# Expert-group order, capacities and positions in 24 VectorE operations at six places instead of about 40 at four

### What does this kernel compute?

```python
def hier_moe(h, w_rg, b_rg, w_re, b_re, w_gate, w_up, w_down):
    hf = h.astype(f32)
    p_grp = softmax(hf @ w_rg + b_rg)                 # 4 groups
    grp = argmax(p_grp)                               # top-1 group of each token
    p_sel = take_along_axis(p_grp, grp)
    le = take_along_axis(einsum('bsd,gde->bsge', hf, w_re) + b_re, grp)
    top_v, top_i = top_k(le, 2)                       # top-2 experts inside it
    wts = p_sel * softmax(top_v)
    comb = scatter of wts to 16 experts
    act = silu(h @ w_gate) * (h @ w_up)               # each expert: 2048 -> 512
    return einsum('bsef,efd->bsd', act * comb, w_down)
# after it: x += ..., and a final rms_norm(x, g_final)
```

### What was edited?

The groups are found by one key (8 times the count, plus a rank), with its minimum, maximum and sum, and all three one-hot rows come from one comparison; positions and first experts are computed for the three passes at once. The work stands after units 18, 21, 25, 38, 46 and 52 instead of 20, 22, 24 and 30. `link` makes VectorE wait for the operation just issued; some operations now go without it. Work that only the later passes need (`fold_ready`, the general repeat's positions, `order_ready`) comes last.

```diff
--- before.py
+++ after.py
@@ -204,7 +204,9 @@
         logits = sb("logits", [P, TB, 20])
         rounds = sb("rounds", [P, 1], I32)
         order_i = sb("order_i", [P, 3], I32)
-        order_f = sb("order_f", [P, 8, 4])
+        order_f = sb("order_f", [P, 6, 4])
+        order_e = sb("order_e", [P, 2, 3, 3])
+        order_p = sb("order_p", [P, 3, TB, 3])
         bank = ctx.enter_context(nc.psum_tensor("bank", [P, 8, N], F32))
 
 
@@ -1204,59 +1206,56 @@
                 V.tensor_scalar(perm[:, b], slots[:], posi[:, 0, b:b + 1], None, ALU.is_equal
                                 ).then_inc(S["perm_ready" if b else "perm_0"], 1)
 
-            count, small, large, mean_, cap, rank_at = (order_f[:, n] for n in range(6))
-            seen = order_f[:, 6]
+            count, key, found, cap, seen = (order_f[:, n] for n in range(5))
+            chosen, base = order_e[:, 0], order_e[:, 1]
             three = slice(1, GROUPS)
-
-            def one_hot(dst, vals, m, op, at):
-
-                link(V.tensor_reduce(m, vals, AX, op))
-                link(V.tensor_scalar(dst, vals, m, None, ALU.is_equal))
-                link(V.tensor_tensor(dst, dst, rank[:, 0, 0:3], ALU.mult))
-                link(V.tensor_reduce(at, dst, AX, ALU.max))
-                link(V.tensor_scalar(dst, dst, at, None, ALU.is_equal))
-
-            def order_small():
-
-                link(V.memset(posi[:, 8], -1.0))
+            WIDE = next(p for p in range(1, GROUPS) if KINDS[p] == 3)
+
+            def order_keys():
+
                 dve.wait_ge(S["pos_mm"], 3)
                 link(V.tensor_copy(count, bank[:, 7, 64:68]))
-                V.tensor_tensor(ones[:, 0:HALF], ident[:, 0:HALF], ident[:, HALF:P], ALU.add
-                                ).then_inc(S["fold_ready"], 1)
-                one_hot(small[:, three], count[:, three], stat[:, 40:41], ALU.min, rank_at[:, 0:1])
-
-            def order_large():
-
-                link(V.scalar_tensor_tensor(seen[:, three], small[:, three], -4.0 * L, count[:, three],
-                                            ALU.mult, ALU.add))
-                one_hot(large[:, three], seen[:, three], stat[:, 40:41], ALU.max, rank_at[:, 1:2])
-                link(V.tensor_tensor(seen[:, three], small[:, three], large[:, three], ALU.add))
-                link(V.tensor_scalar(mean_[:, three], seen[:, three], -1.0, 1.0, ALU.mult, ALU.add))
-                link(V.tensor_tensor(rank_at[:, 2:3], rank_at[:, 0:1], rank_at[:, 1:2], ALU.add))
-                link(V.tensor_scalar(rank_at[:, 2:3], rank_at[:, 2:3], -1.0, 9.0, ALU.mult, ALU.add))
+                link(V.scalar_tensor_tensor(key[:, 0:3], count[:, three], 8.0, rank[:, 0, three], ALU.mult, ALU.add))
+                V.tensor_reduce(found[:, 0:1], key[:, 0:3], AX, ALU.min)
+                V.tensor_reduce(found[:, 1:2], key[:, 0:3], AX, ALU.max)
+                link(V.tensor_reduce(found[:, 3:4], key[:, 0:3], AX, ALU.add))
+
+            def order_groups():
+
+                link(V.scalar_tensor_tensor(found[:, 2:3], found[:, 3:4], found[:, 0:1], found[:, 1:2],
+                                            ALU.subtract, ALU.subtract))
+                link(V.tensor_tensor(chosen, key[:, 0:3].unsqueeze(1).to_broadcast([P, 3, 3]),
+                                     found[:, 0:3].unsqueeze(2).to_broadcast([P, 3, 3]), ALU.is_equal))
+
+            def order_positions():
+
+                link(V.tensor_tensor(order_p[:], pos[:, :, three].unsqueeze(1).to_broadcast([P, 3, TB, 3]),
+                                     chosen.unsqueeze(2).to_broadcast([P, 3, TB, 3]), ALU.mult))
+                link(V.tensor_reduce(posi[:, 1:4], order_p[:], AX, ALU.add))
+                link(V.tensor_scalar(posi[:, 1:4], posi[:, 1:4], 1.0, None, ALU.subtract))
+
+            def order_experts():
+
+                link(V.tensor_tensor(base, chosen, rank[:, 0, three].unsqueeze(1).to_broadcast([P, 3, 3]), ALU.mult))
+                link(V.tensor_reduce(found[:, 0:3], base, AX, ALU.add))
+                link(V.tensor_scalar(found[:, 0:3], found[:, 0:3], -1.0 * PER, 4.0 * PER, ALU.mult, ALU.add))
+                link(V.tensor_copy(order_i[:], found[:, 0:3]))
 
             def order_caps():
 
-                link(V.tensor_scalar(seen[:, 0:3], rank_at[:, 0:3], -1.0 * PER, 5.0 * PER, ALU.mult, ALU.add))
-                link(V.tensor_copy(order_i[:], seen[:, 0:3]))
-                link(V.memset(cap, 1.0 * CAP))
-                for p, chosen in ((1, small), (2, large), (3, mean_)):
-                    if KINDS[p] == 2:
-                        link(V.scalar_tensor_tensor(cap[:, three], chosen[:, three], -1.0 * HALF, cap[:, three],
-                                                    ALU.mult, ALU.add))
+                V.memset(cap[:, 0:1], 1.0 * CAP)
+                link(V.tensor_scalar(cap[:, three], chosen[:, WIDE - 1], 1.0 * (CAP - HALF), 1.0 * HALF,
+                                     ALU.mult, ALU.add))
                 link(V.tensor_tensor(seen, count, cap, ALU.subtract))
                 link(V.tensor_reduce(stat[:, 40:41], seen, AX, ALU.max))
                 link(V.tensor_scalar(stat[:, 41:42], stat[:, 40:41], 0.5, None, ALU.is_gt))
                 link(V.tensor_copy(rounds[:], stat[:, 41:42]))
 
-            def order_positions():
-
-                picked = oh[:, 10, :, 0:3]
-                for p, chosen in ((1, small), (2, large), (3, mean_)):
-                    link(V.tensor_tensor(picked, pos[:, :, three],
-                                         chosen[:, three].unsqueeze(1).to_broadcast([P, TB, 3]), ALU.mult))
-                    link(V.tensor_reduce(oh[:, 11, 0, 0:TB], picked, AX, ALU.add))
-                    link(V.tensor_scalar(posi[:, p], oh[:, 11, 0, 0:TB], 1.0, None, ALU.subtract))
+            def order_general():
+
+                V.tensor_tensor(ones[:, 0:HALF], ident[:, 0:HALF], ident[:, HALF:P], ALU.add
+                                ).then_inc(S["fold_ready"], 1)
+                V.memset(posi[:, 8], -1.0)
                 for b in range(TB):
                     ins = V.scalar_tensor_tensor(posi[:, 4:8, b], pos[:, b], -1.0, cap, ALU.add, ALU.subtract)
                 link(ins)
@@ -1410,7 +1409,8 @@
                 if first and static_le(i, 0):
                     hooks = {4: [route_select], 5: [route_first], 6: [route_second],
                              11: [route_weights], 12: [route_comb], 16: [lambda: combg_copy(0)],
-                             20: [order_small], 22: [order_large], 24: [order_caps], 30: [order_positions]}
+                             18: [order_keys], 21: [order_groups], 25: [order_positions],
+                             38: [order_experts], 46: [order_caps], 52: [order_general]}
                 if kind == 3:
                     for e in range(PER):
                         hooks.setdefault(GATE_AT[e] + 19, []).append(lambda e=e: product(e))
```

### What did one profiled run look like?

One profiled execution on the slowest core, in us unless ns is written; L12 is line 12 of the kernel. 1 busy time (PEld: TensorE's weight loads), 2 busy tenths in 40 slices (PEclk: granted clock), 3 DMA queues, 4 the chain that ended last, 5 costly groups with the idle time before them and its releaser, 6 DMA issues.

```text
span 1236.5 us, 15779 instructions
## 1 busy us (share of the span) xinstructions
PE 1201.8 (97%) x5430; PEld 948.1 (77%) x5430; DVE 935.9 (76%) x1064; ACT 722.8 (58%) x826; POOL 5.6 (0%) x10
## 2 busy tenths in 40 slices
PE   7999999999999999999999999999999999999994
PEld 6788888767778788888888878886668788876663
DVE  4656766568767865556555999978999999798996
ACT  4654454543343254444444867776888687677884
POOL 0000000000000000000000000000000000000000
PEclk9999999999999999999999999999999999999997
DMA  9586655654454466676554999989999999989992
GB/s 330 191 292 178 200 173 171 211 163 145 145 176 155 142 197 196 197 254 244 195 173 155 355 325 387 389 285 347 401 402 386 387 386 387 374 302 366 401 395 103
DMA packets 153613, 329.54 MB, mean 266 GB/s; under 512 B 11484, under 2 KB 12221, under 8 KB 153026
## 3 DMA queue, kind: packets, MB, share of 16 engines
q1 hardware_dynamic: 148320, 319.85, 73.8%
q10 hardware_dynamic: 5218, 8.74, 2.1%
HBM read 326.46 MB, written 2.10 MB: 266 GB/s over the span
## 4 chain that ended last, share of the span: by engine, by line
PE 87%; DVE 10%; ACT 2%; issue 1%; DMA 0%; DVEq 0%; ACTq 0%
PE bank L1493 15%; PE bank L1494 15%; PE bank L1500 15%; PE bank L1871 11%; PE bank L1866 11%; DVE w_lo L818 6%; PE bank L1868 5%; PE bank L1619 2%; PE bank L1860 2%; PE bank L1827 2%; PE bank L1637 1%; PE bank L1910 1%; PE bank L1611 1%; ACT w_hi L436 1%; DVE x_tok L1327 1%
## 5 line engine op out<-in xcount | busy, mean ns | idle before, releaser
L807 DVE TENSOR_TENSOR w_lo<-raw,w_hi 128x1024 fp32r<-128x1024 f32 x212 | 257.1, 1222 | 178.7 <-ACT w_hi L422 176.7
L422 ACT ACTIVATE w_hi<-raw 128x1024 fp32r<-128x1024 f32 x212 | 223.5, 1059 | 256.6 <-PE bank L1500 256.2
L1493 PE MATMUL bank<-w_hi,feat_hi 128*128 128x512 f32 x632 | 254.5, 403 | 2.5 <-ACT w_hi L422 2.5
L1494 PE MATMUL bank<-w_hi,feat_lo 128*128 128x512 f32 x632 | 247.2, 391 | 0.0
L818 DVE TENSOR_TENSOR w_lo<-raw_more,w_hi 128x1024 fp32r<-128x1024 f32 x184 | 219.5, 1220 | 18.4 <-ACT w_hi L436 11.7
L818 DVE TENSOR_TENSOR w_lo<-raw,w_hi 128x1024 fp32r<-128x1024 f32 x180 | 213.9, 1220 | 20.6 <-ACT w_hi L436 13.5
L436 ACT ACTIVATE w_hi<-raw_more 128x1024 fp32r<-128x1024 f32 x184 | 190.6, 1056 | 58.2 <-PE bank L1871 56.6
L436 ACT ACTIVATE w_hi<-raw 128x1024 fp32r<-128x1024 f32 x180 | 186.1, 1056 | 49.0 <-PE bank L1871 48.1
L1866 PE MATMUL bank<-w_hi,mid_hi 128*128 128x512 f32 x480 | 172.7, 398 | 0.0
L1500 PE MATMUL bank<-w_lo,feat_hi 128*128 128x512 f32 x632 | 169.5, 390 | 0.0
L1871 PE MATMUL bank<-w_lo,mid_hi 128*128 128x512 f32 x480 | 152.2, 398 | 3.3 <-DVE w_lo L818 3.3
(11 more groups left out here) (260 smaller groups left out, 1177.9 us busy)
## 6 DMA issues: line engine op xcount, KB each, us to landing
raw<-in_w_in SPq DMA_DIRECT2D x144, 512.0 KB, 4.4
raw<-in_w_gate SPq DMA_DIRECT2D x96, 512.0 KB, 8.0
raw_more<-in_w_up SPq DMA_DIRECT2D x96, 512.0 KB, 7.2
raw<-in_w_down SPq DMA_DIRECT2D x64, 512.0 KB, 8.2
raw_more<-in_w_down SPq DMA_DIRECT2D x64, 512.0 KB, 9.9
raw<-in_w_out SPq DMA_DIRECT2D x32, 512.0 KB, 4.5
raw_more<-in_w_gate SPq DMA_DIRECT2D x32, 512.0 KB, 9.1
raw<-in_w_up SPq DMA_DIRECT2D x32, 512.0 KB, 9.5
```

Of the source, the lines that this page charges most:

```text
L422: nc.scalar.activation(w_hi[:, u % SPLIT], raw[:, u % RAW], ACT.Copy).then_inc(hi_done, 1)
L807: V.tensor_tensor(w_lo[:, u % SPLIT], slot(u), w_hi[:, u % SPLIT], ALU.subtract).then_inc(lo_done, 1)
L1493: mm(acc[b], hi[:, k, cols], w_hi[:, s, j], start=first and j == 0, stop=False)
L1494: mm(acc[b], lo[:, k, cols], w_hi[:, s, j], start=False, stop=False)
```

### How long did it take before?

| what | value |
|---|---|
| measured, median of 3 | 1238.1 us |
| profiled execution, its own time | 1238.42 us |
| its span | 1236.5 us |
| TensorE (PE) busy | 1201.8 us, 97% |
| VectorE (DVE) busy | 935.9 us, 76% |
| ScalarE (ACT) busy | 722.8 us, 58% |
| chain that ended last | PE 87%, DVE 10%, ACT 2%, issue 1%, DMA 0% |
| order_small, after unit 20 | 710.26 to 711.80 us |
| order_large, after unit 22 | 714.08 to 716.15 us |
| order_caps, after unit 24 | 718.43 to 720.12 us |
| order_positions, after unit 30 | 727.54 to 729.70 us |

### What was predicted before the run?

The prediction took TensorE to bound the kernel where the change acts. Stops of some 3.5 us, allowing 0.1 us for a remainder, gave 1238.1 - 3.4 = 1234.7 us, range 1233.7 to 1236.4.

### What happened to the run time?

The edit hardly moved the run time (-0.35%).

The changed kernel takes 1233.91 us (median of 7 runs, 1233.47 to 1234.57), the kernel before in the same sessions 1238.23 us (7 runs). The ratio is 0.9965, 95% interval 0.9955 to 0.9975: 4.3 us less.

A forecast was written before the change was run, and what follows sets the result against it.

The forecast's parts named there:

- The main cause: First expert pass: TensorE's three stops on w_lo, 1.32, 0.50 and 1.10 us, go nearly all, and no new ones come.
- the size and distance of the bursts: Old bursts of 1.5, 2.1, 1.7 and 2.2 us; the first three two units apart, so the lead is not won back.
- The lead as estimated: Four w_hi/w_lo slots let VectorE stand some two units ahead of TensorE, gaining only about 0.2 us per unit.
- The lead that would be left after the burst at unit 18: Lead of 1.6 us at unit 18, brought to about 0.4 us by the 0.9 us burst and unit 19's product.
- The prediction's way to a slower kernel: Thinner lead: 2.5 us at units 38, 46, 52 show in full, 18 and 21 keep about 1.5; 1239.0 us; slower 0.03.
- No later wait: After the first expert pass: no later wait absorbs the gain, so the later stretch moves forward whole.
- The term that was mis-sized: TensorE's stops on w_lo: 2.9 us together, some 3.5 us with stretched neighbouring units; 3.4 us in the sum.
- The burst lengths of the changed kernel: Units 18, 21, 25, 38, 46, 52: 24 operations take 4.4 us, no burst above 1.1; a linked one about 0.2.

### Why was the prediction right, and where its sum was short?

**The main cause, as predicted.** TensorE no longer stops in the first expert pass for w_lo, the low half that VectorE writes of each unit of weights. From the transpose after unit 15 to the second gather of the next pass the trace shows 114.54 us before and 110.49 us after (110.47 in a second trace): 4.05 us of the 4.3 us measured. The stops came from four bursts of small VectorE operations (1.5, 2.1, 1.7 and 2.2 us), each longer than the lead that VectorE's w_lo had over TensorE at that moment. From start to start VectorE needs 1.14 us per unit (3.41 us for the three from 720.12 us) and TensorE 1.36 us, so a lead grows by 0.2 us per unit. The second and third burst came two units after the one ahead, too soon to win it back; the fourth came six units later, when w_lo was again about 1.0 us ahead (without the burst that of unit 31 would have been done at 728.76 us, and its matmuls were due at 729.71 us), and took 2.2 us.

**Lead against burst, not the amount of work.** The prediction rested on the size and distance of the bursts. With all the old operations kept but cut into ten bursts between units 18 and 74, the kernel took 1233.84 us, as fast as the change itself, though the bursts took 7.43 us of VectorE instead of 4.07. With the new operations put back at the four old places it took 1234.90 us: the last burst, 1.1 us long, cost 0.2 us at unit 31, where the old one of 2.2 us had cost 1.3 us. The third was no shorter than before (1.78 against 1.69 us), and unit 25 still lost only 0.04 us instead of 0.64, as the bursts ahead of it had left more of the lead. So fewer operations and wider places are two ways to the same end: the first alone brings 3.4 us (3.5 of the 4.05 us between the transpose and the second gather), the second alone all of it.

**The lead as estimated.** The prediction put the full lead at some two units. With 17 operations in one burst of 2.92 us after unit 46, TensorE lost 0.45 us at the two units behind it and the kernel took 1234.57 us; a full lead thus hides about 2.5 us, 1.8 units. The lead that would be left after the burst at unit 18 and the product behind it was put at 0.4 us, and about 0.4 us it was at the tightest place. In the changed kernel w_lo of unit 22 starts at 712.91 us and, at 1.2 us, is done at 714.1 us; TensorE's load of it starts at 714.55 us and the matmuls 0.2 us behind that:

```profile
714.55 0.41 PEld L1871 LDWEIGHTS bank<-w_lo,mid_hi 128*128 128x128 f32 x2
714.77 0.62 PE L1871 MATMUL bank<-w_lo,mid_hi 128*128 128x512 f32 x2
```

**The late places cost nothing.** The prediction's way to a slower kernel, that the operations moved behind units 38, 46 and 52 would show in full, did not come: every unit from 34 to 47 and from 50 to 71 takes 1.36 us in both kernels. No later wait took the gain back either: from the second gather to the first scatter matmul after TensorE's long wait near the end it is 393.65 us before and 393.71 us after.

**The term that was mis-sized.** The sum gave the stops 3.4 us; they were worth 4.05. It added the three waits of the matmuls, 1.32 + 0.50 + 1.10 = 2.9 us, and about 0.5 us for the units around them. Start to start, the units of before exceed those of after by 0.06 + 0.14 + 1.49 at units 21 to 23, 0.11 + 0.64 + 0.14 at 24 to 26, 1.27 + 0.15 at 31 and 32, and some 0.05 in single hundredths: 4.05 us. A unit that stopped was late by 0.14 to 0.17 us more than its wait row says, and the unit behind it by another 0.11 to 0.15 us. One stop, at unit 21, shows in no wait of a matmul at all, only in one of a weight load (0.32 us, of which 0.20 was lost over two units):

```profile
713.08 0.30 PEld L1871 LDWEIGHTS bank<-w_lo,mid_hi 128*128 128x128 f32 x2 [0.32 <-DVE w_lo L818]
```

The burst lengths of the changed kernel, put at 4.4 us together, were 4.07: small operations that do not depend on each other and carry no wait start 0.07 us apart, not 0.20.

**What is left.** 4.3 - 4.05 = 0.25 us of the median is not placed with certainty. The last matmuls differ by more than that between traces (from the first scatter matmul after the long wait to the start of the last one, 9.93 us before, 8.83 and 9.20 in two traces of the changed kernel), but also between kernels that have the change's operations (9.81 with them at the old places, 8.68 with 17 of them in one burst). Whether the change shifts their mean was not tried.

### What carries over to other kernels?

Work that has to be squeezed between the steps of a feeding engine is hidden as long as each burst is shorter than the engine's lead at that place; here a full lead hid 2.5 us, and it comes back only at the difference of the two paces (here 0.2 us per unit). That four slots for w_lo set the full lead was argued and not tried with another number. So count, before cutting operations, how far apart the bursts stand: spreading them can bring as much as rewriting them. Both together leave a margin: at the tightest unit w_lo was done 0.4 us before its load in the changed kernel, and with the old operations spread the load came only 0.06 us behind it, as close as at the stops of before. Read the loss from the starts of equal steps, not from the sum of the waits: here the waits of the matmuls said 2.9 us and the starts 4.05.

### What did the runs show of the hardware?

- Independent small operations on VectorE with no wait between them overlap: the second and third of three reduces start 0.08 and 0.06 us after the one before, where linked operations of the same size start 0.20 us apart. The Trainium skill, page "VectorE: DVE Perf Modes", section "Rules for kernel authors", advises for chained operations to reduce their number and not the semaphores. That is true for the linked ones here (an operation over 18 elements costs 0.17 us like one over 6), but these reduces of 0.14 to 0.16 us gain from the missing waits, and in this kernel the place of an operation mattered as much as the number.
- A stop of TensorE costs more than its wait: after a wait of 0.5 to 1.3 us the following pair of matmuls takes 0.72 to 0.74 us in the rows instead of 0.62, and the next unit takes 0.11 to 0.15 us longer.
- After TensorE's idle time near 1209 us (3.27 us before the first scatter matmul), the granted clock is at the lower level, 1.2 GHz, for a time that differs from trace to trace. Busy time by stretch, before:

```profile
1214.00:1217.00 3.00, 3.00 (x9) 2.35 (x8) 2.23 (x4) 1.44 (x4) 0.00 (x0) 0.50 0.00 0
1217.00:1220.00 3.00, 3.00 (x10) 2.36 (x9) 2.05 (x4) 0.60 (x1) 0.00 (x0) 0.60 0.00 0
```

and after, where the stretch begins 3.6 us earlier:

```profile
1211.00:1214.00 3.00, 3.00 (x9) 2.21 (x8) 2.73 (x5) 2.04 (x5) 0.00 (x0) 0.58 0.00 0
1214.00:1217.00 3.00, 3.00 (x14) 2.17 (x12) 2.05 (x5) 0.68 (x2) 0.00 (x0) 1.00 0.00 0
```

In 3 us at a clock of 0.50 nine matmuls are counted, at 1.00 fourteen. The same last matmuls take 8.68 to 9.93 us in six traces, longest (9.93 and 9.81) in the two where the lower level lasted longest, about 6 us. The clock is not all of it: in the second trace of the changed kernel (9.20 us, against 8.83 in the first) TensorE also waits 0.37 us for VectorE's y_lo in this stretch. The Trainium skill, page "TensorE: Matmul & The Clock Gate", section "Part 1: The HAM clock gate (the "warmup" mystery)", says of the start of a kernel that the number of slow matmuls varies between runs of one kernel. Here, after idle time near the end, the two traces of the changed kernel differ too: the first pair of matmuls at the short time (0.63 us) starts 4.0 us after the first scatter matmul in one and 3.4 us after it in the other. Differences below about 1 us at the end of such a trace are therefore not read as an effect of an edit.
